# Keys made already turned by their product, and the end of the heads re-ordered, in a two-layer hybrid decoder trunk

**Trace summary.** One profiled execution on the slowest core, in us unless ns is written; L12 is line 12 of the kernel. 1 busy time (PEld: TensorE's weight loads), 2 busy tenths in 40 slices (PEclk: granted clock), 3 DMA queues, 4 the chain that ended last, 5 costly groups with the idle time before them and its releaser, 6 DMA issues.

```text
span 888.0 us, 12530 instructions
## 1 busy us (share of the span) xinstructions
PE 861.7 (97%) x4274; PEld 724.4 (82%) x4274; DVE 699.5 (79%) x754; ACT 571.1 (64%) x611; POOL 120.0 (14%) x153
## 2 busy tenths in 40 slices
PE   6998999999999998999999999999999999999995
PEld 6996888888888997787888888888888888888874
DVE  5898764554554798779889989988898899898996
ACT  6557453443443638467777777777777777778773
POOL 2233010000000305349200001001001010010401
PEclk9999999999999999999999999999999999999999
DMA  9608485555554452349999999999999999999981
GB/s 322 256 1 282 150 294 192 185 190 191 188 172 134 163 190 96 118 174 328 383 376 382 389 385 382 384 383 382 388 380 388 375 380 384 393 377 386 396 313 47
DMA packets 128958, 250.39 MB, mean 282 GB/s; under 512 B 10278, under 2 KB 51340, under 8 KB 128924
## 3 DMA queue, kind: packets, MB, share of 16 engines
q1 hardware_dynamic: 124960, 236.22, 74.0%
q0 software_dynamic: 2480, 8.95, 2.8%
q10 hardware_dynamic: 1484, 4.77, 1.3%
HBM read 242.04 MB, written 7.86 MB: 281 GB/s over the span
## 4 chain that ended last, share of the span: by engine, by line
PE 90%; DVE 4%; ACT 2%; issue 1%; POOL 1%; DMA 1%; ACTq 0%; POOLq 0%; DVEq 0%
PE bank L1570 28%; PE bank L1572 28%; PE bank L1571 28%; PE bank L1636 1%; DVE w_lo L1128 1%; PE bank L1983 1%; ACT pr L985 1%; PE bank L1593 1%; ACT w_hi L851 1%; DMA yg<-in_kv_norm 1%; PE bank L1967 0%; PE bank L1663 0%; ACT act_hi L873 0%; ACTq L423 0%; PE bank L1817 0%
## 5 line engine op out<-in xcount | busy, mean ns | idle before, releaser
L1128 DVE TENSOR_TENSOR w_lo<-raw,w_hi 128x2048 fp32r<-128x2048 f32 (+3 forms) x224 | 509.2, 2281 | 97.3 <-ACT w_hi L851 96.8
L851 ACT ACTIVATE w_hi<-raw 128x2048 fp32r<-128x2048 f32 (+3 forms) x224 | 425.3, 1903 | 100.9 <-PE bank L1572 100.8
L1570 PE MATMUL bank<-w_hi,act_lo 128*128 128x512 f32 (+1 forms) x720 | 284.4, 395 | 4.6 <-DVE act_lo L1330 2.6
L1572 PE MATMUL bank<-w_hi,act_hi 128*128 128x512 f32 (+1 forms) x720 | 280.5, 390 | 0.0
L1571 PE MATMUL bank<-w_lo,act_hi 128*128 128x512 f32 (+1 forms) x720 | 280.1, 389 | 0.0
L1570 PEld LDWEIGHTS bank<-w_hi,act_lo 128*128 128x128 f32 x720 | 136.1, 189 | 35.7 <-issue 9.2
L1572 PEld LDWEIGHTS bank<-w_hi,act_hi 128*128 128x128 f32 x720 | 135.9, 189 | 27.6
L1571 PEld LDWEIGHTS bank<-w_lo,act_hi 128*128 128x128 f32 x720 | 136.2, 189 | 25.8
L1570 PE MATMUL bank<-w_hi,sm_lo 128*128 128x512 f32 (+1 forms) x336 | 133.5, 397 | 0.0
L1572 PE MATMUL bank<-w_hi,sm_hi 128*128 128x512 f32 (+1 forms) x336 | 130.6, 389 | 0.0
L1571 PE MATMUL bank<-w_lo,sm_hi 128*128 128x512 f32 (+1 forms) x336 | 130.0, 387 | 0.0
(11 more groups left out here) (265 smaller groups left out, 748.1 us busy)
## 6 DMA issues: line engine op xcount, KB each, us to landing
raw<-in_expert_w_gate SPq DMA_DIRECT2D x112, 512.0 KB, 5.6
raw<-in_expert_w_up SPq DMA_DIRECT2D x112, 512.0 KB, 6.6
raw<-in_expert_w_down SPq DMA_DIRECT2D x112, 512.0 KB, 5.9
raw<-in_dense_w_gate SPq DMA_DIRECT2D x22, 512.0 KB, 3.8
raw<-in_dense_w_up SPq DMA_DIRECT2D x22, 512.0 KB, 4.9
raw<-in_dense_w_down SPq DMA_DIRECT2D x22, 512.0 KB, 4.4
raw<-in_w_in SPq DMA_DIRECT2D x16, 512.0 KB, 6.1
raw<-in_w_out SPq DMA_DIRECT2D x16, 512.0 KB, 4.5
```

What stands on the lines that cost most here:

```text
L851: act.activation(w_hi[:, split_slot(first, c), 0:width], raw[:, raw_slot(first, c), 0:width], ACT.Copy).then_inc(hi_made, 1)
L1128: dve.tensor_tensor(w_lo[:, s, 0:width], raw[:, raw_slot(first, c), 0:width], w_hi[:, s, 0:width].bitcast(F32), ALU.subtract).then_inc(lo_ ...
L1570: pe.matmul(o, a_l, b_h, start=start, stop=False, **k)
L1572: return pe.matmul(o, a_h, b_h, start=False, stop=stop, **k)
```

**Old kernel.**

- median of 3 runs: 891.63 us (890.06 to 892.42)
- the profiled execution, its own time: 889.8 us
- its span in the profile: 888.0 us
- TensorE matmul busy: 861.7 us (97%)
- TensorE weight load busy: 724.4 us (82%)
- VectorE busy: 699.5 us (79%)
- ScalarE busy: 571.1 us (64%)
- GpSimd (POOL) busy: 120.0 us (14%)
- granted TensorE clock, mean: 0.998
- chain that ended last: PE 90%, DVE 4%, ACT 2%, issue 1%, POOL 1%, DMA 1%

**Computes.**

```python
for l in range(2):
    z = rmsnorm(x, norm_mix[l]) @ w_in[l]
    x_lru, y_gate, c_q, c_kv, k_rope = split(z)            # 512 | 512 | 256 | 128 | 32 columns
    # group A: gated linear recurrence over the 256 tokens
    xc = causal_depthwise_conv(x_lru, conv_w[l], conv_b[l])
    lru_out = rg_lru(xc, ...) * gelu(y_gate)
    # group B: latent attention, 8 heads
    q = (rmsnorm(c_q) @ w_uq[l]).reshape(256, 8, 64 + 32)
    kv = (rmsnorm(c_kv) @ w_ukv[l]).reshape(256, 8, 64 + 64)
    q_nope, q_rope = q[..., :64], rope(q[..., 64:])
    k_nope, v = kv[..., :64], kv[..., 64:]
    attn = causal_softmax((q_nope @ k_nope.T + q_rope @ rope(k_rope).T) / sqrt(96)) @ v
    x = x + concat(lru_out, attn) @ w_out[l]
    x = x + ffn(rmsnorm(x))        # l = 0: dense SwiGLU; l = 1: top 2 of 8 experts, SwiGLU
return rmsnorm(x) * norm_final     # (1, 256, 1024) float32
```

**Modification.** The nope keys of all heads come out of their product with the channels on the partitions (two heads in a tile), because the w_ukv weights, re-ordered as keys first and values behind them while they are split, are now the stationary operand for the keys. The rope key is scaled by POOL, turned once on TensorE, copied by VectorE and spread by POOL over the heads. An even head is contracted over 96 rows (nope 0 to 63, rope 64 to 95), an odd head over 128 (rows 0 to 31 zeros in the key, rope 32 to 63, nope 64 to 127). Only queries are still turned per head. At the end of the heads: the first four heads are normalised one step earlier, both engines make their split (`o_split(0)`) at another place, ScalarE rounds chunk 10 ahead of the second decay, and POOL makes the low part of chunk 10.

```diff
-        kcat = sb("kcat", [P, NB, N_HEADS, QK])
+        kT = sb("kT", [P, 2, N_HEADS // 2, SEQ])
-        qcat = xn[:, :, 0:N_HEADS * QK].rearrange("p b (h d) -> p b h d", h=N_HEADS)
+        qcat = xn[:, :, 0:N_HEADS * P].rearrange("p b (h d) -> p b h d", h=N_HEADS)
+        q_pairs = xn[:, :, 0:N_HEADS * P].rearrange("p b (h d) -> p b h d", h=N_HEADS // 2)
+        krx = gg[:, 0, :].rearrange("p (b d) -> p b d", b=NB)
...
-        qkT = sb("qkT", [QK, 2, 2 * SEQ])
+        qT = sb("qT", [P, 2, SEQ])
...
+        def keys_first(t):
+            return t.rearrange("p (h w d) -> p w h d", h=N_HEADS, w=2)
+        def in_two(t):
+            return t.rearrange("p (w h d) -> p w h d", h=N_HEADS, w=2)
+        def head_rows(h):
+            return P if h % 2 else QK
...
# POOL
+                pool.memset(krx[:, :, 0:QK_ROPE], 0.0)
                 pool.wait_ge(rope_key_ready, l + 1)
                 for b in range(NB):
-                    ins = pool.tensor_scalar(kcat[:, b, :, QK_NOPE:], kr[:, b, :].unsqueeze(1).to_broadcast([P, N_HEADS, QK_ROPE]),
+                    ins = pool.tensor_scalar(krx[:, b, QK_ROPE:3 * QK_ROPE].rearrange("p (k d) -> p k d", k=2),
+                                             kr[:, b, :].unsqueeze(1).to_broadcast([P, 2, QK_ROPE]),
                                              rstd[:, b:b + 1], None, ALU.mult)
+                ins.then_inc(rope_key_scaled, 1)
+
+                pool.wait_ge(rope_key_copied, l + 1)
+                for rows_at, odd in ((slice(0, 64), 1), (slice(64, 96), 0)):
+                    ins = pool.tensor_copy(kT[rows_at, odd, 1:, :],
+                                           kT[rows_at, odd, 0, :].unsqueeze(1).to_broadcast([rows_at.stop - rows_at.start, N_HEADS // 2 - 1, SEQ]))
                 ins.then_inc(rope_key_spread, 1)
...
                 pool.tensor_tensor(gg[:], gg[:], yg[:], ALU.mult).then_inc(gelu_ready, 1)
+                c = FIRST["mix", l] + 10
+                pool.wait_ge(hi_made, c + 1)
+                pool.tensor_tensor(w_lo[:, c % SPLIT, :], raw[:, c % RAW, :], w_hi[:, c % SPLIT, :].bitcast(F32),
+                                   ALU.subtract).then_inc(tenth_lo_made, 1)
...
# ScalarE
-                for b in range(NB):
-                    src = bk[4 + b][:].rearrange("p (h d) -> p h d", h=4)
-                    act.activation(kcat[:, b, 4:8, 0:QK_NOPE], src[:, :, 0:QK_NOPE], ACT.Copy)
-                    ins = act.activation(vv[:, b, 4:8, :], src[:, :, QK_NOPE:], ACT.Copy)
-                ins.then_inc(high_heads_copied, 1)
+                for odd in range(2):
+                    half = slice(64 * odd, 64 * odd + 64)
+                    act.activation(kT[half, odd, 2:4, :], bk[3][half, :].rearrange("p (t n) -> p t n", t=2), ACT.Copy)
+                act.activation(vv[:, 1, :, :], bk[5][:].rearrange("p (h d) -> p h d", h=N_HEADS), ACT.Copy).then_inc(high_heads_copied, 1)
...
                 for i in range(N_HEADS + 1):
-                    if i == N_HEADS:
-                        o_split(0)
                     if 1 <= i <= N_HEADS:
                         exps(i - 1)
+                    if i == 7:
+                        o_split(0)
...
-                    if i == 7:
-                        decay(1)
                     if i == N_HEADS:
                         hi(first, 10)
+                        decay(1)
                 root(0)
                 root(1)
                 o_split(1)
...
# VectorE
-                lo(first, 5, KVL // P * w_ukv.shape[2])
+                KV = 2 * N_HEADS * V_HEAD
+                s = split_slot(first, 5)
+                dve.wait_ge(hi_made, first + 6)
+                dve.tensor_tensor(in_two(w_lo[:, s, 0:KV]), keys_first(raw[:, raw_slot(first, 5), 0:KV]),
+                                  in_two(w_hi[:, s, 0:KV]).bitcast(F32), ALU.subtract).then_inc(lo_made, 1)
+                dve.wait_ge(rope_key_turned, l + 1)
+                dve.tensor_copy(kT[0:64, 1, 0, :], bk[3][0:64, SEQ:])
+                dve.tensor_copy(kT[64:96, 0, 0, :], bk[3][64:96, SEQ:]).then_inc(rope_key_copied, 1)
...
+                lo(first, 7)
                 dve.wait_ge(used, first + 6)
-                for b in range(NB):
-                    src = bk[2 + b][:].rearrange("p (h d) -> p h d", h=4)
-                    dve.tensor_copy(kcat[:, b, 0:4, 0:QK_NOPE], src[:, :, 0:QK_NOPE])
-                    ins = dve.tensor_copy(vv[:, b, 0:4, :], src[:, :, QK_NOPE:])
-                ins.then_inc(low_heads_copied, 1)
-                lo(first, 7)
+                for odd in range(2):
+                    half = slice(64 * odd, 64 * odd + 64)
+                    dve.tensor_copy(kT[half, odd, 0:2, :], bk[2][half, :].rearrange("p (t n) -> p t n", t=2))
+                dve.tensor_copy(vv[:, 0, :, :], bk[4][:].rearrange("p (h d) -> p h d", h=N_HEADS)).then_inc(low_heads_copied, 1)
...
-                    dve.tensor_copy(qkT[:, h % 2, :], bk[h % 2][0:QK, :]).then_inc(qk_copied, 1)
+                    n = head_rows(h)
+                    dve.tensor_copy(qT[0:n, h % 2, :], bk[h % 2][0:n, 0:SEQ]).then_inc(qk_copied, 1)
...
                     if i >= 1:
                         mask_max(i - 1)
+                    if i == N_HEADS:
+                        o_split(0)
                     if i >= 2 + ACT_TURNS:
                         p_turn(i - 2)
...
-                    if i == 7:
+                    if i == 6:
                         heads_norm(0)
-                o_split(0)
                 p_turn(N_HEADS - 1)
...
-                lo(first, 10)
                 heads_norm(1)
...
                     if k == 0:
+                        dve.wait_ge(tenth_lo_made, l + 1)
+                        dve.sem_inc(lo_made, 1)
                         lo(first, 11)
...
# TensorE
-                pe.wait_ge(rope_key_ready, l + 1)
+                pe.wait_ge(rope_key_scaled, l + 1)
+                for b in range(NB):
+                    ins = pe.transpose(bk[3][0:QK, SEQ + b * P:SEQ + (b + 1) * P], krx[:, b, 0:QK], ident[:])
+                ins.then_inc(rope_key_turned, 1)
...
+                pe.wait_ge(rope_key_copied, l + 1)
                 pe.wait_ge(conv_input_copied, l + 1)
                 s = chunk(first, 5)
-                for j in range(2):
-                    for b in range(NB):
-                        m = slice(b * P, (b + 1) * P)
-                        n = slice(j * 512, (j + 1) * 512)
-                        ins = three(bk[2 + 2 * j + b][:], c_hi[:, QT, m], c_lo[:, QT, m], w_hi[:, s, n], w_lo[:, s, n],
-                                    start=True, stop=True)
+                KV = N_HEADS * V_HEAD
+                for t in range(N_HEADS // 2):
+                    m = slice(t * P, (t + 1) * P)
+                    three(bk[2 + t // 2][:, (t % 2) * SEQ:(t % 2 + 1) * SEQ], w_hi[:, s, m], w_lo[:, s, m],
+                          c_hi[:, QT, :], c_lo[:, QT, :], start=True, stop=True)
+                for b in range(NB):
+                    m = slice(b * P, (b + 1) * P)
+                    ins = three(bk[4 + b][:], c_hi[:, QT, m], c_lo[:, QT, m], w_hi[:, s, KV:2 * KV], w_lo[:, s, KV:2 * KV],
+                                start=True, stop=True)
                 ins.then_inc(used, 1)
...
+                    d = slice(QK_NOPE, QK_NOPE + P) if h % 2 else slice(0, QK)
                     for b in range(NB):
-                        pe.transpose(bk[h % 2][0:QK, b * P:(b + 1) * P], qcat[:, b, h, :], ident[:])
-                    for b in range(NB):
-                        ins = pe.transpose(bk[h % 2][0:QK, SEQ + b * P:SEQ + (b + 1) * P], kcat[:, b, h, :], ident[:])
+                        ins = pe.transpose(bk[h % 2][0:head_rows(h), b * P:(b + 1) * P], q_pairs[:, b, h // 2, d], ident[:])
                     ins.then_inc(qk_turned, 1)
...
+                    d = head_rows(h)
+                    q, k = qT[0:d, h % 2, :], kT[0:d, h % 2, h // 2, :]
+                    pe.matmul(bk[2 + h % 2][:, 0:P], q[:, 0:P], k[:, 0:P], start=True, stop=True)
+                    pe.matmul(bk[2 + h % 2][:, P:3 * P], q[:, P:2 * P], k, start=True, stop=True).then_inc(scores_summed, 1)
...
                 pe.wait_ge(queries_ready, l + 1)
-                pe.wait_ge(low_heads_copied, l + 1)
-                pe.wait_ge(rope_key_spread, l + 1)
                 for i in range(N_HEADS + 3):
+                    if i == 1:
+                        pe.wait_ge(low_heads_copied, l + 1)
+                        pe.wait_ge(rope_key_spread, l + 1)
```

More of the change, by code:

```diff
@@ L133, in trunk @@
         ts = sb("ts", [P, LT, SEQ])
-        kcat = sb("kcat", [P, NB, N_HEADS, QK])
+        kT = sb("kT", [P, 2, N_HEADS // 2, SEQ])
         vv = sb("vv", [P, NB, N_HEADS, V_HEAD])
         cn = tr[:, 0:CT, :].rearrange("p t n -> p (t n)").rearrange("p (b n) -> p b n", b=NB)
-        qcat = xn[:, :, 0:N_HEADS * QK].rearrange("p b (h d) -> p b h d", h=N_HEADS)
+        qcat = xn[:, :, 0:N_HEADS * P].rearrange("p b (h d) -> p b h d", h=N_HEADS)
```

(35 more changed lines are left out.)

**Effect.** Run time went up by 0.64%.

The changed kernel takes 896.18 us (median of 4 runs, 895.96 to 896.57), the kernel before beside it 890.85 us. The ratio is 1.0064 (95% interval 1.0051 to 1.0077): slower by about 5.3 us, where 885.6 us were forecast.

A forecast was written before the change was run, and what follows sets the result against it. TensorE bounds the kernel except during the heads, where the chain of waits runs through VectorE and ScalarE. Savings of 1.3 + 0.3 + 0.5 + 0.9 = 3.0 us a layer, 6.0 in two, give 885.6 us, between 882.6 and 889.2.

The forecast's parts named there:

- the step that gave the low part of the third w_out chunk: End of the heads: 2.29 us leave VectorE; POOL takes about 4.8 us, with room until TensorE wants the chunk.
- A second step: End of the heads: of VectorE's spared 2.29 us only 0.9 count, as the second decay stands behind the chunk's rounding.
- the forecast was 3.0 us less: Each layer's mixer: 1.3 + 0.3 + 0.5 + 0.9 = 3.0 us saved, 6.0 us in two layers.
- 1.3 us for the shorter copies and the spared transposes: Heads where VectorE or ScalarE leads: some five of eight copies count, 0.26 us less each on VectorE; 1.3 us a layer.
- 0.3 for the first heads: First heads, where TensorE is full: transposes saved less two new ones for the rope key, some 0.3 us.
- 0.5 for the earlier normalisation: First four heads normalised one step earlier: should end the wait of the turn behind it, 0.5 us.
- What the change adds: Strided writes, two rope key copies and POOL's spread: all where VectorE has idle time, no term in the sum.
- The rival named in the forecast: Late decay, root and POOL subtraction: recurrence and split delay TensorE before the third chunk, 890.5 us; no chance of its own.

**Why the prediction was wrong.**

The forecast was 885.6 us; 896.2 us were measured, and the kernel before takes 890.9. It failed in the step that gave the low part of the third w_out chunk (the difference between the weights and their rounded part) to POOL: 4.8 us were allowed for it (it takes 4.55), and it was said that POOL has room until TensorE wants the chunk. That was true of POOL, and not the question: what POOL's work does to VectorE was put at nothing. A second step had only its size wrong: 0.9 of the 2.29 us that VectorE is spared were to count, and 0.4 did where the low part was as good as left out.

**The main cause.** While POOL subtracts, VectorE can't run an operation that reads two tensors in SBUF, and the other way round: whoever comes second waits until the first has finished. The recurrence's gated input, an operation of VectorE on two SBUF tensors of 128x1020, took 1.21 us before and 5.08 us in the changed kernel, in both layers: it started 0.55 us after POOL's subtraction, which took 4.55 us, and ended 1.08 us behind POOL's end. The last four heads' normalisation stood behind it, TensorE waited 4.30 us instead of 0.89 for that, and then ran at a fallen clock. With POOL's subtraction cut from 2048 to 1024 columns the gated input took 2.93 us and the kernel 889.5 us; cut to 8 columns, 1.22 us and 884.2 us (the chunk's low part is then left out, and 1.3 us of the profiled execution's lead lie ahead of the heads). With the low part given back to VectorE, 2.29 us more work for it, the kernel took 890.5 us. With that part of the change alone, on the kernel before, it took 893.1 us where that kernel takes 890.3. Counted per layer, the forecast was 3.0 us less and the profile shows 2.67 us more: 3.87 us of the difference are the later start on the last heads (against the subtraction cut to 8 columns), 1.2 the clock behind it in layer 0, and 0.6 were missing even with the low part left out.

The Trainium skill, "SBUF — State Buffer", section "Who interferes with whom", has the rule: a DVE instruction with two SBUF inputs contends with a GpSimd instruction that reads SBUF, and the one that issues first has the shared ports for its whole length. The traces agree: with POOL's subtraction halved to 2.40 us it ends at 81.66 us, and VectorE's operation at 82.73 us, 1.07 us later, as in the changed kernel. The same section of the Trainium skill says that an operation of VectorE with at most one SBUF input, outside its two-port modes, does not contend. The traces agree here too: with POOL's part alone put on the kernel before, the normalisation of the heads, whose large input is in PSUM, ran within POOL's subtraction and took its usual 0.76 us.

It could have been read before. In the trace of the kernel before, a low part on VectorE took 3.06 us, where the others take 2.28, and POOL's 1024-column operation behind it took 2.98 us, where the same form takes 1.04:

```profile
59.77 3.06 DVE L1128 TENSOR_TENSOR w_lo<-raw,w_hi 128x2048 fp32r<-128x2048 f32 x1
...
58.79 1.89 POOL L717 TENSOR_TENSOR gg<-yg 128x1024 f32<-128x1024 f32 x1 [26.19 <-DVE yg L1348]
60.77 2.98 POOL L718 TENSOR_SCALAR gg<-gg 128x1024 f32<-128x1024 f32 x1
```

VectorE waited for L717 (60.68 + 2.28 = 62.96, measured end 62.83), and then L718 waited for VectorE (62.83 + 1.04 = 63.87, measured end 63.75). No engine is shown idle: the wait is inside the duration. A mean over the form hides it, and so does the busy time.

**The clock was no term of the sum.** Behind the 4.30 us of idleness the matmuls ran 0.43 us apart instead of 0.23, which is the lower of the two levels, 1.2 GHz for 2.4. From 86 to 88 us the granted clock was 0.50. Set against the kernel before, TensorE was 2.03 us late when it began to turn (transpose) the last heads in layer 0 and 3.20 us late six matmuls of the product on; in layer 1, 4.73 us at the turn and 6.51 us when the clock was back. That is 1.2 and 1.8 us, 3.0 us in all. With TensorE kept busy through the wait by 34 extra matmuls, the product's matmuls were 0.23 us apart from the first, so idleness was the cause; from the turn to the same place in the next layer that kernel took 230.35 us and the changed one 231.61, the same 1.2 to 1.3 us. The Trainium skill, "TensorE: Matmul & The Clock Gate", section "What's actually happening", says that the array runs at one of two rates according to how busy it has been; the spacings of 0.43 and 0.23 us agree.

**The heads gained 1.9 of the 2.1 us a layer that were forecast, but not where.** 1.3 us for the shorter copies and the spared transposes, 0.3 for the first heads and 0.5 for the earlier normalisation were counted. From TensorE's arrival at the query product (w_uq) to the first matmul of the w_out product it took 41.23 us before and 39.29 after in layer 0, 41.22 and 39.31 in layer 1. The parts missed and made up for each other. What the change adds (strided writes, copies of the rope key) was put at nothing, in a stretch where VectorE was said to have idle time; VectorE was busy for 11.79 of the 12 us from 36 to 48 us, and its first query copy came 1.12 us later, counted from that arrival. Over the next six copies, each 0.41 us long instead of 0.68, 1.6 us were won back. The last 1.45 us came in the last steps, where the first heads' normalisation and split stand at new places and 0.5 were counted. These parts were not undone one by one, so that the sum came near is luck, and what each gave is not shown.

**Where the lead went.** 0.9 of the low part's 2.29 us were counted, since the second decay now comes behind the chunk's rounding. In every profile with the decay late, VectorE waited 1.67 or 1.68 us for it, ahead of the gated input. With the low part as good as left out and all else in place, TensorE turned the last heads 2.38 us sooner behind its arrival than before; 1.94 of them are the heads' lead, so taking the low part away altogether gave 0.4, not 0.9. A layer took 2.39 us less than before; 3.0 were forecast. With the low part on VectorE, the turn came only 0.17 us sooner, TensorE waited 2.64 us for it instead of 0.89, its clock fell, and the kernel took 890.5 us against 890.4. So POOL's part explains why the kernel became slower, and without it the late decay and the fallen clock behind it still used up what the heads had won. A kernel with the low part on VectorE and the decay at its old place was not run, so it isn't shown that the lead would then reach the end.

**The rival named in the forecast** had decay, root and subtraction come late and the recurrence hold TensorE up before the third chunk, at 890.5 us (its own words, that the 3 us a layer are given back, would make 891.6). The lateness was there, but at another place and mainly for another reason: TensorE never waited for the third chunk, it waited ahead of it, for the heads. Putting the second decay back to its old place with POOL's subtraction kept gave 892.5 us; the gated input was then 2.15 us, and the product with the root, VectorE's next operation on two SBUF tensors, 4.50 us instead of 1.21. So the order of the decay chooses which of VectorE's operations is caught, and is worth 3.6 us, but with either order the kernel is slower than before.

**What to carry to other kernels.**

Before giving POOL an operation because POOL is idle, look at what VectorE does in that time: each of its operations on two SBUF tensors waits for the whole of a POOL instruction that reads SBUF, and all that stands behind it in VectorE's program waits too. Put POOL's long operations beside stretches where VectorE reads from PSUM. Cutting them into short ones may help as well, since a waiting operation got in between two of POOL's instructions; no run here tried it. In a trace the sign is an operation whose duration is longer than that of the same form elsewhere, ending one normal duration behind the other engine's; search for it by form, since idle time shows nothing.

**What the runs showed that was not expected.**

- The exclusion works both ways and lets the waiting one in between two instructions. In the kernel with the decay back, VectorE's gated input waited through POOL's gelu product (77.83 us, 2.15 us long) and was then served ahead of POOL's next instruction, whose record starts at 78.85 us and is 5.58 us long instead of 4.55.
- A wait of nearly the same length does not always bring the clock down. With the half-width subtraction TensorE waited 2.15 us in layer 0 and its matmuls stayed 0.23 us apart; in layer 1 it waited 2.13 us, and seven of them in a row were 0.43 us apart, at a granted clock of 0.50. At the end of the heads the clock fell behind waits of 4.30, 3.13, 3.08, 2.66 and 2.64 us in the profiled executions, and not behind 2.19, 2.18 and 0.89 us.
- The kernel before is not always at full clock either. In 11 of its 19 runs beside the first experiments the mean granted clock was 0.997 or 0.998 and the time 888.95 to 890.71 us; in the other eight it was 0.991 to 0.994 and the time 890.89 to 893.16 us. The profile kept of it is of the first kind, so none shows where its clock falls.
- A float32 matmul on 128 columns appears as two records of TensorE, 0.11 us apart, so 34 of them made 68 records and filled 7.75 us; about 4 us had been reckoned.
